# Moving one norm matmul a few instructions later, fetching kept outputs by quarters, and placing four output tiles at earlier steps

## The chip, the cores and the metric

The kernel runs on all eight cores of one Trainium2 chip. Each core computes one element of the batch, with no traffic between cores. The metric is the device time in microseconds (us) of the slowest core; lower is better.

The engines are called PE (TensorE; its weight loads are a separate track, PEld), ACT (ScalarE), DVE (VectorE), POOL (GpSimd) and SP (SyncE, which here only issues transfers). Each runs its own program in order and waits on semaphores where it needs another engine's result.

## The reference, cut to what matters

For one batch element, x is 2048 tokens by 1024 channels. Two layers run one after the other, each as x <- x + gate * Mixer(RMSNorm(x) * (1 + scale) + shift). Layer 0 is a gated causal convolution; the change does not touch it. Layer 1 is dilated window attention:

```python
proj = h @ w_in                       # three groups of q, k, v for 16 heads of 64, and z
for g, (window, dilation) in enumerate(((128, 1), (512, 4), (2048, 16))):
    q = rms_norm(q, q_norm[g]); k = rms_norm(k, k_norm[g])
    o_g, lse_g = dilated_window_group(q, k, v, window, dilation, slopes)
wts = softmax(stack(lses))            # merge of the groups, per head
o = sum(wts[..., None] * stack(outs))
return (o * silu(z)) @ w_out          # 2048 x 1024 by 1024 x 1024
```

## The kernel before, in words

**Layer 1, the step loop.** Two heads are handled at a time, so there are eight head pairs hp = 0..7. For each pair the projections are a list ITEMS of NI = 40 items of kinds k, q, v and z, each one quarter r of the tokens (512 tokens): items 0 to 11 are group 0, items 12 to 17 groups 1 and 2 of quarter 0, items 18 to 21 the four z items, then (k, q, v) of groups 1 and 2 for quarters 1, 2 and 3 (items 22 to 27, 28 to 33, 34 to 39). One global step t projects item t % 40 of pair t // 40. All engines go through the same STEPS = 338 steps, of which the first 320 have an item.

Attention lags behind. A pair has NP = 40 packs of scores; step t computes pack t - 13 (LAG = 13) in `scores` (L665), ACT takes its exponential in `exp_scores` (L895), DVE multiplies by a mask one step later (L1224 to L1234), and PE adds the weighted values of pack t - 16 in `values` (L682, L691). `values` is called only for packs from NP0 = 16 on; the first of each three also does the 16 small matmuls of group 0 (L682). After each third pack ACT makes the denominators in `denominators` (L906, L908) and DVE the gated output in `gated` (L1243, L1250), which ends in the tile uT.

**The norm of a query.** For a q item at step t, ACT squares the projection (`square`, L870), one step later PE sums the squares over the head with one matmul by a matrix of ones (`norm_sum`, L583), ACT makes the reciprocal root of it (`rstd`, L847 and L850), and DVE scales the query (`scale`, L1176) two steps after the item. The z items go through ACT in pairs (`gate`, L876) with a Silu, whose function table isn't that of the exponential.

**Order of PE in one step:** project, norm_sum of step t - 1's q item, key_norms (L594), scores, values, turn (transposes), out_nearly.

**Kept outputs.** uT of the pairs 0 to 6 is stored to DRAM by SP in four quarters per pair (L388). When the projections no longer need the tile hT, all seven are read back into it (L393). The last pair's uT stays where it is. The weights of the output matrix (wo1, eight parts) are loaded by POOL in the last pair, each part into the slot of a projection weight once its last item is done (L1435); the eighth follows item 38.

**The output stage.** 32 tiles n (128 tokens by 512 channels), each the sum of eight matmuls of 512 columns (L699), one for each pair. NEARLY = 5 of the tiles are begun within the last steps by `out_nearly`, with the seven pairs that are kept, and after the loop receive only the eighth matmul; tiles 5 to 31 have all eight after the loop. Tile n uses bank n % 8; `take` makes PE wait for the bank's last reader. For bank 0 that is `scale` of the last query. DVE multiplies by the gate and adds x (L1290, L1295), and SP stores y.

The last rows of `out_nearly` in step order, before:

```python
FIRST_OUT = STEPS - 2 * NEARLY + 1          # 329: tiles 0..4 at steps 329, 331, 333, 335, 337
```

Of the kernel before, what the change touches and what calls it, by code (L numbers as in the profile page):

```python
# [74 lines left out]
def rem(q):  # L75
    return q // 4 + 4 * (q % 4)
# [34 lines left out]
ITEMS = [(kind, 0, r) for r in range(4) for kind in "kqv"]  # L111
# [3 lines left out]
NI = len(ITEMS)  # L115
# [43 lines left out]
    ITEM_BANK[_it] = _b  # L159
NORM_BANK = {it + 1: ITEM_BANK[it] for it in TRIPLES}  # L160

NREG = 3
STEPS = 8 * NI + LAG + 5


NEARLY = 5
FIRST_OUT = STEPS - 2 * NEARLY + 1


def item_at(t):  # L170

    return divmod(t, NI) if 0 <= t < 8 * NI else None


def ring_before(hp, r):

    return divmod(4 * hp + r - NREG, 4)

# [11 lines left out]
def build():  # L190
    nc = bass.Bass("TRN2", target_bir_lowering=False, dynamic_dma_scratch_size=4096)
    sem = {n: nc.alloc_semaphore(n) for n in SEMS}
# [11 lines left out]
    em_in = [nc.alloc_semaphore(f"em_in{i}") for i in range(2)]  # L204
    w1_in = [nc.alloc_semaphore(f"w1_in{i}") for i in range(len(WTILES))]
    uT_out = [nc.alloc_semaphore(f"uT_out{i}") for i in range(4)]
    uT_in = [nc.alloc_semaphore(f"uT_in{i}") for i in range(7)]

    def dram(name, shape, kind="ExternalInput"):
        return nc.dram_tensor(name, list(shape), F32, kind=kind).ap()  # L210
# [16 lines left out]
    uT_d = nc.dram_tensor("uT_keep", [7, 128, S], BF16, kind="Internal").ap()  # L227
# [5 lines left out]
    hT = nc.alloc_sbuf_tensor("hT", [128, 8, S], BF16)  # L233
# [94 lines left out]
    sdt = ar.alloc([512], F32)  # L328
    qr = {(g, h): ar.alloc([NREG, 512], BF16) for g in (1, 2) for h in range(2)}
    kr = {g: ar.alloc([NREG, 512], BF16) for g in (1, 2)}  # L330
    rk0 = ar.alloc([16, 2], F32)
    rkr = {(g, n): ar.alloc([4, 2], F32) for g in (1, 2) for n in range(NREG)}
    lnk = ar.alloc([2, 32], F32)
# [21 lines left out]
    def sp_program(e):  # L355
        e.dma_start(out=vecs[:, :], in_=vecs_d).then_inc(sem["vecs_in"], 16)
        e.dma_start(out=cT[:, :], in_=cT_d).then_inc(sem["cT_in"], 16)
        for tt in range(NT):
            e.dma_start(out=xs[:, tt, :], in_=x_c[rem(tt)]).then_inc(xy_moved[tt], 16)  # L359

        for n in range(34):
            cc, r = divmod(n, 4)
            if n < 32:
                e.wait_ge(sem["u"], n + 1)
                e.dma_start(out=u_d[cc, 4 * r:4 * r + 4].rearrange("q c i -> c q i"), in_=ub[:, 4 * r:4 * r + 4, :]
                            ).then_inc(u_moved[r], 16)
            if n == 3:
                e.dma_start(out=cbias, in_=cbias_d.broadcast_to([128, D])).then_inc(sem["cbias_in"], 16)
            if n in (16, 18, 20, 22):
                l, half = divmod((n - 16) // 2, 2)  # L370
                e.dma_start(out=gate_rep[:, l, half * 512:half * 512 + 512],
                            in_=gateb_d[0:1, l * D + half * 512:l * D + half * 512 + 512].broadcast_to([128, 512])
                            ).then_inc(gbias_in[2 * l + half], 16)
            cb = READ_AT.get(n)
            if cb is not None:
                if cb >= 2:
                    e.wait_ge(sem["conv_mm"], 4 * (cb - 1))
                elif cb == 0:
                    e.wait_ge(sem["pad"], 2)
                for k in range(4):  # L380
                    e.wait_ge(u_moved[k], 16 * (cb + 1))
                e.dma_start(out=uph[cb % 2][:, :, 2:130], in_=u_d[cb].rearrange("q (a g) i -> (q a) g i", a=8)
                            ).then_inc(uph_in[cb % 2], 16)

        for hp in range(7):
            for r in range(4):
                e.wait_ge(sem["uT"], 8 * hp + 2 * r + 2)
                e.dma_start(out=uT_d[hp][:, r * 512:(r + 1) * 512], in_=uT[:, r * 512:(r + 1) * 512]).then_inc(uT_out[r], 16)  # L388
        e.wait_ge(sem["item_mm"], 8 * NI)
        for r in range(4):  # L390
            e.wait_ge(uT_out[r], 112)
        for hp in range(7):
            e.dma_start(out=hT[:, hp, :], in_=uT_d[hp]).then_inc(uT_in[hp], 16)  # L393
        for tt in range(NT):
            e.wait_ge(sem["x_add"], 32 + 2 * (tt + 1))
            e.dma_start(out=y_c[rem(tt)], in_=xs[:, tt, :]).then_inc(xy_moved[tt], 16)
        for tt in range(NT):
            e.wait_ge(xy_moved[tt], 32)


    def pe_program(e):
        hold = {b: None for b in range(8)}

        def take(b, s_, n):

            if hold[b] is not None:
                e.wait_ge(*hold[b])
            hold[b] = (sem[s_], n)
# [154 lines left out]
        for n in range(TAIL):  # L563
# [8 lines left out]
            t4, k = divmod(n - TURN_LAG, 8)  # L572
# [4 lines left out]
        def norm_sum(t):  # L577
            hp, it = divmod(t, NI)
            n = 12 * hp + Q_BEFORE[it]
            e.wait_ge(sem["sq"], n + 1)  # L580
            b = NORM_BANK[it]
            take(b, "ln_q", n + 1)
            e.matmul(banks[b][:, :], lhsT=bdones, rhs=sqt[:, :], start=True, stop=True).then_inc(sem["nrm_mm"], 1)  # L583
# [14 lines left out]
        def is_kind(t, kind):  # L598
            at = item_at(t)
            return at is not None and ITEMS[at[1]][0] == kind  # L600
# [42 lines left out]
        def scores(hp, a):  # L643
# [8 lines left out]
            for kb, ncol, off in jobs:  # L652
                if g == 0:
                    keys, queries, o = k0, q0[h][:, :], kb * 128
                else:
                    n = (4 * hp + r) % NREG
                    keys, queries, o = kr[g][:, n, :], qr[g, h][:, n, :], (kb % 4) * 128
# [10 lines left out]
        def values(hp, a):  # L668
            h, g, r, jobs = PACKS[a]
            u = 2 * r + h  # L670
            bank = banks[6 + u % 2]
            n = NU * hp + a - NP0
            e.wait_ge(sem["pmask"], NP * hp + a + 1)
            if (a - NP0) % 3 == 0:
                e.wait_ge(sem["v"], 12 * hp + max(V_DONE[0, 3], V_DONE[1, r], V_DONE[2, r]))
                if hp == 0:
                    e.wait_ge(sem["v_ones"], 3)
                take(6 + u % 2, "onum", 8 * hp + u + 1)
                for kb in range(16):
                    nb = 2 if kb < 15 else 1  # L680
                    p_ = P0[h][:, kb * 256 + 32 * nb * r:kb * 256 + 32 * nb * (r + 1)].rearrange("p (j l) -> p j l", j=4)
                    e.matmul(bank[:, :].rearrange("p (j i) -> p j i", j=4)[:, :, 8 * kb:8 * (kb + nb)],  # L682
                             lhsT=Vt[0][:, kb, 64 * h:64 * h + 128], rhs=p_,
                             start=(kb == 0), stop=False, skip_group_check=True)
            for kb, ncol, off in jobs:
                j = kb % 4
                p_, out = PT[n % 4][:, off:off + ncol], bank[:, 128 * j:128 * j + 128]
                if g == 1:
                    p_ = p_.rearrange("p (j i) -> p j i", j=4)
                    out = bank[:, :].rearrange("p (j i) -> p j i", j=4)[:, :, 32 * j:32 * j + ncol // 4]  # L690
                mm = e.matmul(out, lhsT=Vt[g][:, kb, 64 * h:64 * h + 128], rhs=p_,  # L691
                              start=False, stop=False, skip_group_check=True)
            mm.then_inc(sem["pv_mm"], 1)
# [8 lines left out]

        def out_nearly(n):
            if n == 0:
                for kc in range(7):
                    e.wait_ge(uT_in[kc], 16)
                e.wait_ge(sem["wo1_in"], 128)
            take(n % 8, "og", 32 + n + 1)
            out_part(n, range(7))

        for t in range(STEPS):
            if item_at(t):
                project(t)
            if t in LATER_1:
                later(LATER_1[t], 5)
            if 0 <= t - LAST_TURN < 4:
                transposes(1, 3, xn1, (2 * (t - LAST_TURN), 2 * (t - LAST_TURN) + 1))
            if is_kind(t - 1, "q"):
                norm_sum(t - 1)
            if is_kind(t - 3, "k") and ITEMS[(t - 3) % NI][1:] in KNORMS:  # L720
                key_norms(t - 3)
            if pack_at(t - LAG):
                scores(*pack_at(t - LAG))
            at = pack_at(t - LAG - 3)
            if at and at[1] >= NP0:
                values(*at)
            if item_at(t) and 0 <= t % NI - TURN0 < 4:
                turn(t // NI, t % NI - TURN0)
            k, odd = divmod(t - FIRST_OUT, 2)
            if 0 <= k < NEARLY and not odd:  # L730
                out_nearly(k)

        e.wait_ge(sem["uT"], 64)
        for n in range(32):
            if n < NEARLY:
                mm = out_part(n, (7,))
            else:
                take(n % 8, "og", 32 + n + 1)
                mm = out_part(n, range(8))
            mm.then_inc(sem["out_mm"], 1)  # L740
# [811 lines left out]
```

## Time and profile before

| what | value |
|---|---|
| time before, median of 3 runs | 1194.72 us (1193.24 to 1195.62) |
| the profiled execution, its own time | 1194.52 us |
| its span, core 5, the slowest | 1192.8 us |
| spans of the other cores | 1177.6 to 1189.5 us |
| PE busy | 1101.9 us, 92% of the span |
| DVE, ACT, POOL busy | 838.4, 742.9, 260.3 us |
| step loop of layer 1 (first L583 to the end of the last L699 of the loop) | about 373 to 1139.6 us |
| output stage after the loop | 1139.9 to 1187.7 us |

The profile is of one execution. Times in its rows are counted from the first instruction of the core; between the span (1192.8) and the execution's own time (1194.52) lie 1.7 us. A busy share says little by itself: the question for a change is which wait ends last in the stretch that it touches.

### The profile page before, as it was taken

How to read it: one execution, taken by the hardware profiler on the slowest of the kernel's cores; microseconds unless marked ns; L12 is line 12 of the kernel's file. 1: busy time of each engine (PE TensorE's matmuls, PEld its weight loads, DVE VectorE, ACT ScalarE, POOL GpSimd, SP SyncE). 2: the span in 40 equal slices, each digit the busy share in tenths (PEclk: the TensorE clock that was granted, in tenths of full speed). 3: DMA queues.
4: the chain of work that ended last, by engine and by line, in shares of the span. 5: the costliest groups of instructions: out<-in, count | busy, mean ns of one | idle time of the engine just before them, and what ended most of it. 6: DMA issues, size and time to landing. Idle time of an engine off the chain costs nothing.

```text
span 1192.8 us, 29010 instructions; the slowest of 8 cores (1177.6 to 1192.8 us)
## 1 busy us (share of the span) xinstructions
PE 1101.9 (92%) x9633; PEld 673.7 (56%) x9633; DVE 838.4 (70%) x1386; ACT 742.9 (62%) x1600; POOL 260.3 (22%) x291
## 2 busy tenths in 40 slices
PE   1289998999998999999999999999999999999898
PEld 1244554556554566656666656567566566666543
DVE  2444777954896658867867768867867867876686
ACT  4321111244664588888887887887887887887810
POOL 2303344310233312212112112212111211111100
PEclk9779999999999999999999999999999999999799
DMA  9927687285304503213213113211221130320533
GB/s 227 212 51 140 115 143 139 41 141 84 60 1 76 102 10 59 39 27 59 37 28 59 37 28 54 42 28 30 45 48 28 37 59 12 54 42 5 161 124 159
DMA packets 66238, 84.86 MB, mean 71 GB/s; under 512 B 37296, under 2 KB 42032, under 8 KB 66096
## 3 DMA queue, kind: packets, MB, share of 16 engines
q0 software_dynamic: 22032, 48.87, 25.9%
q1 hardware_dynamic: 44064, 34.14, 9.9%
q8 instruction: 84, 1.38, 0.5%
q14 instruction: 58, 0.48, 0.1%
HBM read 115.60 MB, written 16.25 MB: 111 GB/s over the span
## 4 chain that ended last, share of the span: by engine, by line
PE 80%; DMA 7%; ACT 3%; issue 3%; DVE 3%; SPq 1%; POOL 1%; DVEq 0%; ACTq 0%; POOLq 0%
PE bank L630 36%; PE bank L617 8%; PE bank L485 8%; PE bank L665 6%; PE bank L699 4%; PE bank L691 3%; DMA xs<-x 3%; PE bank L546 3%; PE bank L682 2%; PE bank L533 2%; DMA arena<-ada_w 2%; PE bank L583 2%; SPq L359 1%; DMA conv_in<-arena 1%; PE bank L502 1%
## 5 line engine op out<-in xcount | busy, mean ns | idle before, releaser
L630 PE MATMUL bank<-hT,arena 128*128 128x512 bf16 x2048 | 484.2, 380 | 0.5 <-ACT arena L847 0.5
L630 PEld LDWEIGHTS bank<-hT,arena 128*128 128x128 bf16 x2048 | 192.9, 98 | 187.3 <-issue 2.5
L895 ACT ACTIVATE arena<-bank,arena 128x256 bf16<-128x256 f32 (+1 forms) x768 | 276.1, 423 | 18.7 <-PE bank L665 17.4
L1176 DVE SCALAR_TENSOR_TENSOR arena<-bank,gq,arena 128x512 bf16<-128x512 f32 x192 | 208.5, 1128 | 84.9 <-ACT arena L850 84.1
L1418 POOL TENSOR_TENSOR arena<-arena 128x512 bf16<-128x512 bf16 x96 | 99.6, 1039 | 491.5 <-DVE arena L1200 491.5
L485 PE MATMUL bank<-hT,arena 128*128 128x512 bf16 x512 | 118.7, 389 | 7.2 <-ACT hT L790 4.7
L617 PE MATMUL bank<-arena,hT 128*128 128x128 bf16 x2048 | 124.7, 219 | 0.0
L665 PE MATMUL bank<-arena 128*128 128x256 bf16 (+1 forms) x768 | 119.6, 251 | 4.2 <-ACT arena L895 3.7
L617 PEld LDWEIGHTS bank<-arena,hT 128*128 128x128 bf16 x2048 | 119.9, 106 | 3.0 <-issue 1.9
L1228 DVE TENSOR_TENSOR arena<-arena 128x512 bf16<-128x512 bf16 x176 | 83.6, 475 | 51.4 <-ACT arena L895 50.3
L847 ACT ACTIVATE arena<-bank,epsb 128x512 f32<-128x512 f32 x96 | 66.0, 687 | 79.2 <-PE bank L583 78.4
L665 PEld LDWEIGHTS bank<-arena 128*128 128x128 bf16 x768 | 64.6, 98 | 54.9 <-issue 6.8
L485 PEld LDWEIGHTS bank<-hT,arena 128*128 128x128 bf16 x512 | 50.0, 100 | 66.1 <-issue 13.8
L803 ACT ACTIVATE arena<-bank 128x512 f32<-128x512 f32 x32 | 19.1, 597 | 106.9 <-PE bank L485 96.3
L870 ACT ACTIVATE arena<-bank 128x512 bf16<-128x512 f32 x96 | 57.3, 597 | 24.2 <-PE bank L630 22.7
L691 PE MATMUL bank<-arena 128*128 128x128 bf16 (+1 forms) x512 | 71.3, 242 | 0.1
L1200 DVE CAST arena<-bank 128x512 bf16<-128x512 f32 x96 | 66.0, 687 | 0.0
L850 ACT ACTIVATE arena<-arena 128x512 f32<-128x512 f32 x96 | 60.4, 629 | 8.8
L1376 POOL DMA_DIRECT2D arena<-w x80 | 43.7, 549 | 85.8 <-PE bank L630 64.5
L546 PE MATMUL bank<-arena 128*128 128x512 bf16 x256 | 59.8, 379 | 1.3 <-DVE arena L1128 1.3
L461 PE MATMUL bank<-cstb,arena 128*128 128x128 bf16 x128 | 14.1, 310 | 50.3 <-POOL arena L1316 50.3
L533 PE MATMUL bank<-hT,arena 128*128 128x512 bf16 x256 | 59.2, 379 | 1.3 <-DVE arena L1036 1.3
(119 smaller groups left out, 1530.3 us busy)
## 6 DMA issues: line engine op xcount, KB each, us to landing
arena<-w POOLq DMA_DIRECT2D x80, 256.0 KB, 5.1
arena<-ada_w POOLq DMA_DIRECT2D x24, 512.0 KB, 8.5
xs<-x SPq DMA_DIRECT2D x16, 512.0 KB, 19.2
y<-xs SPq DMA_DIRECT2D x16, 512.0 KB, 2.6
arena<-w POOLq DMA_DIRECT2D x8, 512.0 KB, 9.8
conv_in<-arena SPq DMA_DIRECT2D x32, 128.0 KB, 5.7
arena<-conv_in SPq DMA_DIRECT2D x8, 512.0 KB, 6.1
arena<-wo POOLq DMA_DIRECT2D x16, 256.0 KB, 6.1
```

Of the source, the lines that this page charges most:

```text
L485: mm = e.matmul(banks[b][:, :], lhsT=wsl[cc % 2][:, dc, 128 * half:128 * half + 128], rhs=hT[:, dc, r * 512:(r + 1) * 512], start=(dc == 0 ...
L533: mm = e.matmul(banks[n % 4][:, :], lhsT=zsl0[cc][:, dc, :], rhs=hT[:, dc, t4 * 512:(t4 + 1) * 512], start=(dc == 0), stop=(dc == 7))
L546: mm = e.matmul(banks[pb][:, :], lhsT=gt(t4, kc)[:, tt % 4 * 128:tt % 4 * 128 + 128], rhs=wo0s[:, kc, (n % 2) * 512:(n % 2 + 1) * 512], st ...
L617: mm = e.matmul(banks[b][:, blk * 128:(blk + 1) * 128], lhsT=hT[:, dc, 512 * r + first:512 * r + last:by], rhs=w[:, dc, :], start=(dc == 0 ...
L630: mm = e.matmul(banks[b][:, :], lhsT=w[:, dc, :], rhs=hT[:, dc, r * 512:(r + 1) * 512], start=(dc == 0), stop=(dc == 7))
L665: mm = e.matmul(out, lhsT=keys[:, o:o + 128], rhs=queries, start=True, stop=True)
L691: mm = e.matmul(out, lhsT=Vt[g][:, kb, 64 * h:64 * h + 128], rhs=p_, start=False, stop=False, skip_group_check=True)
L847: e.activation(out=sdt[:, :], in_=banks[NORM_BANK[it]][:, :], func=AF.Ln, scale=1.0 / 64, bias=epsb[:, 0:1]).then_inc(sem["ln_q"], 1)
L895: x = e.activation(out=dst[:, off:off + ncol], in_=banks[4 + a % 2][:, off:off + ncol], func=AF.Exp, scale=rk)
L1176: a = e.scalar_tensor_tensor(out=dst.rearrange("p (j i) -> p j i", j=4), in0=banks[ITEM_BANK[it]][:, :].rearrange("p (i j) -> p j i", j=4) ...
L1228: e.tensor_tensor(out=pt, in0=pt, in1=em[:, None, :].broadcast_to([128, 2, 256]), op=ALU.mult).then_inc(sem["pmask"], 1)
L1418: e.tensor_tensor(out=dst, in0=src, in1=src, op=ALU.mult).then_inc(sem["ksq"], 1)
```

## The change

Three things are edited.

- The norm matmul of one q item of each pair, the first q item behind the z items (LATE_NORM, item 23), is issued later in its step: behind the calls of key_norms, scores and values instead of ahead of them.
- The kept outputs are read back by quarters of the tokens: 28 transfers of 128 KB instead of 7 of 512 KB. Quarter r waits for the last item of the last pair that reads this quarter of hT (LAST_USE: items 18, 27, 33 and 39 done), instead of all waiting for the end of the projections. PE waits for a quarter before its first tile that needs it.
- Output tiles 0 to 3 are begun at steps 321, 324, 327 and 330 instead of 329, 331, 333 and 335; tile 4 stays at step 337.

```diff
+LATE_NORM = [it for it, (kind, _, _) in enumerate(ITEMS) if kind == "q" and it > ITEMS.index(("z", 0, 3))][0]
-FIRST_OUT = STEPS - 2 * NEARLY + 1
+OUT_AT = {8 * NI + 1 + 3 * k: k for k in range(4)}
+OUT_AT[STEPS - 1] = 4
+LAST_USE = [max(it for it, (_, _, r_) in enumerate(ITEMS) if r_ == r) + 1 for r in range(4)]
...
-        e.wait_ge(sem["item_mm"], 8 * NI)
         for r in range(4):
+            e.wait_ge(sem["item_mm"], 7 * NI + LAST_USE[r])
             e.wait_ge(uT_out[r], 112)
-        for hp in range(7):
-            e.dma_start(out=hT[:, hp, :], in_=uT_d[hp]).then_inc(uT_in[hp], 16)
+            for hp in range(7):
+                e.dma_start(out=hT[:, hp, r * 512:(r + 1) * 512], in_=uT_d[hp][:, r * 512:(r + 1) * 512]).then_inc(uT_in[r], 16)
...
         def out_nearly(n):
             if n == 0:
-                for kc in range(7):
-                    e.wait_ge(uT_in[kc], 16)
+                e.wait_ge(uT_in[0], 112)
                 e.wait_ge(sem["wo1_in"], 128)
...
-            if is_kind(t - 1, "q"):
+            late = (t - 1) % NI == LATE_NORM
+            if is_kind(t - 1, "q") and not late:
                 norm_sum(t - 1)
...
                 values(*at)
+            if is_kind(t - 1, "q") and late:
+                norm_sum(t - 1)
...
-            k, odd = divmod(t - FIRST_OUT, 2)
-            if 0 <= k < NEARLY and not odd:
-                out_nearly(k)
+            if t in OUT_AT:
+                out_nearly(OUT_AT[t])
...
             else:
+                if n % 8 == 0:
+                    e.wait_ge(uT_in[n // 8], 112)
                 take(n % 8, "og", 32 + n + 1)
                 mm = out_part(n, range(8))
```

## Rows read from the trace of the kernel before

**Rows 1.** The page: the chain that ended last, shares of the span.

```profile
PE 80%; DMA 7%; ACT 3%; issue 3%; DVE 3%; SPq 1%; POOL 1%; DVEq 0%; ACTq 0%; POOLq 0%
```

**Rows 2.** PE's waits from 420 to 1112 us: us in total, times, longest.

```profile
PE bank L583 <- ACT arena L870: 10.3, 8, 1.3
```

**Rows 3.** Timeline of PE, core 5, one such wait: start, us, then the instructions.

```profile
799.68 0.38 PE L583 MATMUL bank<-arena,cstb 128*128 128x512 bf16 x1 [1.29 <-ACT arena L870]
799.90 0.38 PE L665 MATMUL bank<-arena 128*128 128x256 bf16 x2
800.12 1.24 PE L630 MATMUL bank<-hT,arena 128*128 128x512 bf16 x5
```

**Rows 4.** Timeline of ACT, core 5, the same stretch.

```profile
798.83 0.60 ACT L870 ACTIVATE arena<-bank 128x512 bf16<-128x512 f32 x1
```

**Rows 5.** Timeline of PE, core 5, from the last items to the output stage.

```profile
1115.75 0.33 PE L665 MATMUL bank<-arena 128*128 128x256 bf16 x2 [0.41 <-ACT arena L895]
...
1127.54 3.14 PE L699 MATMUL bank<-arena,hT 128*128 128x512 bf16 x7
...
1131.91 1.67 PE L699 MATMUL bank<-arena,hT 128*128 128x512 bf16 x7
1133.42 0.39 PE L665 MATMUL bank<-arena 128*128 128x128 bf16 x4
...
1139.88 1.24 PE L699 MATMUL bank<-arena 128*128 128x512 bf16 x5 [0.24 <-DVE arena L1250]
```

**Rows 6.** Timeline of ACT, core 5, the same stretch.

```profile
1115.63 0.59 ACT L906 ACTIVATE arena<-bank 64x512 f32<-64x512 f32 x1
...
1131.21 1.58 ACT L895 ACTIVATE arena<-bank,arena 128x256 bf16<-128x256 f32 x4 [1.60 <-PE bank L665]
1133.96 1.14 ACT L895 ACTIVATE arena<-bank,arena 128x128 bf16<-128x128 f32 x4 [1.17 <-PE bank L665]
```

**Rows 7.** Timeline of DVE, core 5: the last query scaled.

```profile
1113.57 2.15 DVE L1176 SCALAR_TENSOR_TENSOR arena<-bank,gq,arena 128x512 bf16<-128x512 f32 x2 [0.86 <-ACT arena L850]
```

**Rows 8.** Timeline of ACT on core 1: three packs and their denominators, then a later exponential.

```profile
1114.02 0.59 ACT L906 ACTIVATE arena<-bank 64x512 f32<-64x512 f32 x1
...
1115.35 2.66 ACT L895 ACTIVATE arena<-bank,arena 128x256 bf16<-128x256 f32 x8
1118.04 0.60 ACT L906 ACTIVATE arena<-bank 64x512 f32<-64x512 f32 x1
...
1123.59 1.58 ACT L895 ACTIVATE arena<-bank,arena 128x256 bf16<-128x256 f32 x4 [0.22 <-PE bank L665]
```

**Rows 9.** Timeline of PE on core 1.

```profile
1117.80 0.61 PE L682 MATMUL bank<-arena 128*128 128x64 bf16 x16 [0.47 <-DVE arena L1234]
...
1118.48 0.33 PE L665 MATMUL bank<-arena 128*128 128x256 bf16 x2
...
1123.06 0.38 PE L665 MATMUL bank<-arena 128*128 128x256 bf16 x2
```

**Rows 10.** Busy time by stretch on core 5: length, PE, PEld, DVE, ACT, POOL, granted clock, DMA.

```profile
1112.00:1117.00 5.00, 2.85 (x38) 1.62 (x36) 3.52 (x6) 4.68 (x13) 0.00 (x0) 1.00 0.95 204
1117.00:1131.00 14.00, 11.39 (x85) 7.17 (x86) 8.61 (x20) 11.45 (x30) 0.00 (x0) 0.51 0.52 211
```

**Rows 11.** The same columns on core 1.

```profile
1112.50:1116.00 3.50, 3.11 (x32) 2.05 (x29) 2.10 (x6) 3.27 (x10) 0.00 (x0) 0.51 0.99 404
1116.00:1121.50 5.50, 2.76 (x40) 1.99 (x40) 3.87 (x11) 5.25 (x16) 0.00 (x0) 1.00 0.59 238
```

**Rows 12.** The eighth weight part (core 5), its landing, and the longest landing on any core (core 2).

```profile
L1435 POOL DMA_DIRECT2D arena<-wo x1: 591/591/591, 1110.6 to 1110.6; - x1
DMA to landing us min/median/max: 3.7/3.7/3.7
...
DMA to landing us min/median/max: 8.4/8.4/8.4
```

**Rows 13.** Issues of the kept outputs' stores: KB each, median us to landing.

```profile
uT_keep<-arena SPq DMA_DIRECT2D x28, 128.0 KB, 4.4
```

More of the change, by code:

```diff
@@ L206, in build @@
     uT_out = [nc.alloc_semaphore(f"uT_out{i}") for i in range(4)]
-    uT_in = [nc.alloc_semaphore(f"uT_in{i}") for i in range(7)]
+    uT_in = [nc.alloc_semaphore(f"uT_in{i}") for i in range(4)]
     def dram(name, shape, kind="ExternalInput"):
```

## The prediction

> **What bounds the kernel now.** I first read the chain that ended last: PE has 80% of it [rows 1]. So the first question is where PE is idle, and which of those times the change can fill. PE's waits over the eight head pairs name one only: `norm_sum` waits for ACT's Square eight times, 1.3 us each, 10.3 us together [rows 2]. Then I read the timelines of PE and ACT from the last items to the output stage, where the steps have no projection left. There ACT paces the loop: three packs of exponentials and one pair of denominators take 4.03 us, ACT without a gap (1114.02 to 1118.04 on core 1) [rows 8], while PE has holes; from 1112 to 1117 us it is busy for 2.85 of 5 us [rows 10]. Last I read the granted clock by stretch. On core 5 it falls to the lower level (1.2 GHz) after that stretch and stays there to 1131 [rows 10]. Its first early tile therefore takes 3.14 us instead of 1.51 (1131.91 to 1133.42, where the next matmul starts) [rows 5], and ACT waits 1.60 and 1.17 us for scores queued behind tiles [rows 6]. The loop ends, and the output stage begins at 1139.88, after a wait of only 0.24 us for uT [rows 5].
>
> **The norm matmul.** LATE_NORM is item 23, so the move is in step 24 of each pair. Scores are there for pack 24 - 13 = 11, `values` would be for pack 24 - 16 = 8, which is below NP0 and isn't called, and key_norms has no k item at step 21. So the norm passes only the two matmuls of one pack's scores. They cost 0.22 us (799.90 to 800.12) [rows 3] and now stand behind the 1.29 us wait. Can they run inside it? They need the bank that pack 9's exponential frees. ACT runs in order and issues that exponential ahead of the Square that starts at 798.83 [rows 4], so the bank is free more than half a us before the norm starts at 799.68 [rows 3]. The norm itself isn't later, since its wait is for ACT, and ACT's reciprocal root behind it isn't either. The next projection starts 0.22 us sooner. Eight pairs: 8 x 0.216 = **-1.7 us**. The rest of each wait, about 1.07 us, stays: it comes from the function tables of the z gates. A loss is excluded short of the scores being unready; a gain beyond 0.22 each would need ACT to be sooner, and nothing there changes.
>
> **The fetch.** SP issues 28 transfers instead of 7. Before, all wait for item 39. Now 21 of them go during the last pair's items, beside PE work at full rate. The nearest row for one of 128 KB is the store: 4.4 us to landing [rows 13]. Quarter 0 starts behind item 18 of the last pair, more than 60 us ahead of the first tile. Quarter 3 starts at about 1112 and is needed by tile 24, at about 1172. Even seven times 4.4 us in single file, 31 us, is hidden. The stores of pair 6 stand ahead on SP's queue, but are done by then. I take 0; the far bound is also 0 unless the transfers slow the weight part below.
>
> **Tile 0 at step 321.** It waits for three things. The quarter is there. Bank 0 waits for the last query's `scale`, which ends at 1113.57 + 2.15 = 1115.72 [rows 7]. The eighth weight part is issued at 1110.6 and lands 3.7 us later, 1114.3 [rows 12], though that tile doesn't use it. So tile 0 starts at about 1115.8 and ends at 1117.3. Queued behind it on PE are scores of pack 29, before at 1115.75 [rows 5]. A score matmul's start is 0.53 us ahead of its exponential (1123.06 to 1123.59) [rows 8, 9], so that exponential can start at 1117.85. ACT, which begins the denominators at 1115.63 [rows 6], is free for it at 1115.63 + 1.33 + 0.73 = 1117.69. Late by 0.16 (1.33 is a pair of denominators, 1114.02 to 1115.35 [rows 8]; 0.73 one pack's exponentials).
>
> **Tiles 1 to 3**, at the higher clock. The first weighted values of a new unit start 3.78 us after the denominators begin (1114.02 to 1117.80) and take 0.68 [rows 8, 9]; tile 1.51; exponential 0.53 after: 6.5 us. ACT would be ready at 4.03 + 2.06 = 6.09 us, plus the lateness that it already has. Step by step this gives late by about 0.18, 0.24 and 0.18. The last exponential ends at 1115.63 + 3 x 4.03 + 3.99 + 0.76 = 1132.5, where it now ends at 1133.96 + 1.14 = 1135.10 [rows 6]: -2.6. The closing part (values, two pairs of denominators, two gated products) is 4.78 us now; without tile 2 ahead of the last values it loses 0.1. **Loop: -2.7 us** on core 5.
>
> **The clock ahead of the output stage.** Only tile 4 is left at step 337, so PE ends it about 2.4 us behind the last exponential and uT comes 4.7 behind: PE is idle for some 2.3 us where it now waits 0.24. Where PE had long holes the clock fell [rows 10]; where it was busy half the time in short pieces, 2.76 of 5.5 us, it held [rows 11]. One idle of 2.3 us is nearer to the first. A fall lasts as on core 1, 3.5 us [rows 11], and costs half of it: **+1.7 us**. Bounds 0 and 3.1 (it begins inside the idle time and a second stretch follows).
>
> A rule of the Trainium skill speaks against the tail too. In rows 11 half-busy PE kept the higher clock, and by that the loop gives its 2.7. "TensorE: Matmul & The Clock Gate", section "A second HAM failure mode: psum-queue depth-cycling", holds that frequent small idle times of PE between groups of matmuls make its clock swing between the two levels. By that rule a tile of the loop would run at the lower one, and the loop would give 2.7 - 1.6 = 1.1.
>
> **Sum.** -1.7 - 2.7 + 1.7 = -2.7. Against the profiled execution: 1194.5 - 2.7 = 1191.8. That execution is 0.2 below the median, so **1192.0**.
>
> **Rivals.**
> 1. *The clock holds ahead of the output stage.* For it: the loop is now denser. Against it: 2.3 us without a matmul. -1.7 - 2.7 = -4.4: 1190.3.
> 2. *The clock falls within the loop as well*, PE being idle at 1112 to 1115 as before [rows 10], where the first tile comes only at 1115.8. One tile at 3.14 instead of 1.51: -2.7 + 1.6 = -1.1: 1193.6. A core whose clock mostly held before would look like this too, its loop having less to win (core 1 about 1 us).
> 3. *The norm's move does nothing*, because the scores aren't ready in the wait or ACT takes the time back at the next norm: -1.0: 1193.7.
> 4. *Slower: tile 0 waits for the weight part it doesn't need.* The longest landing of such a part on any core is 8.4 us [rows 12]; here 1110.6 + 8.4 = 1119.0, so PE stands 3.2 us with scores and values behind it, the clock falls, tiles 0 and 1 run at half (2 x 1.6), and the output stage pays its 1.7: -1.7 - 2.7 + 3.2 + 3.2 + 1.7 = +3.7: 1198.4. It decides for slower once the part lands later than about 1117.7. Against it: on this core the eighth part landed in 3.7 us with the whole fetch beside it, and now only a quarter of the fetch is.
>
> **How the numbers follow.** Forecast 0.45, rival 1 0.2, rival 2 0.22, rival 3 0.07, rival 4 0.06. A change of 0.2% (2.4 us) is about what a measurement of this kernel can tell from none, that is 1192.3. The forecast lies just past that bound, so I give it 0.3 of its 0.45 as faster, all of rival 1, and 0.05 of rivals 2 and 3: faster 0.55, same 0.4, slower 0.05. The range 1189.8 to 1194.0 takes in rivals 1 to 3 and leaves out rival 4 and the second half of the clock's bound.
>
> **What would show it.** The waits of L583 for L870 fall from 1.29 to about 1.07 us, eight times, with L665 ahead of them. The first L699 starts within half a us of the end of the last L1176, instead of 11.8 us behind it (1115.72 to 1127.54), with 1.5 us a tile; ACT's exponentials run with gaps of some 0.2 us; the last one ends about 16.8 us behind that L1176 instead of 19.4. Between the last L699 of the loop and the five closing matmuls there are 2.3 us, and the first tiles behind them take 3 us if the clock falls. A first L699 that waits for a transfer, or 3 us tiles within the loop, would make the prediction wrong.

## The result, and the profile after

The changed kernel takes 1189.74 us (median of 10 runs) against 1193.98 us: the ratio is 0.9962, with a 95% interval of 0.9947 to 0.9977. Timed again beside the last experiments below, the ratio was 0.9975 (0.9953 to 0.9997). So it is faster, by 0.38% and 0.25%. The prediction was 1192.0 us and faster by 0.23%; the first result lies 0.06 us below its range and 0.6 us below the time of its first rival. The base moved as well: the prediction stood on 1194.72 us (three executions), and the ten now on record have 1193.98, so the same 2.7 us from there would have given 1191.3. The profiled execution took 1191.88 us, its slowest core (core 0) 1190.2 us.

Lines have moved: `norm_sum` is L587, scores L669, values L686 and L695, projections L634 and L621, output tiles L703; on ACT the Square is L877, the logarithm of the root L854, the exponentials L902 and the denominators L913.

First PE's waits, 420 to 1115 us, core 0. They answer to [rows 2].

```profile
PE bank L669 <- ACT arena L902: 5.9, 9, 0.7
PE bank L587 <- ACT arena L877: 1.8, 8, 0.2
```

The wait has split in two. Eight of the nine waits of scores, 5.5 us together, are new: PE now comes to them before the bank is free. The timeline of PE shows one such place (it answers to [rows 3]):

```profile
797.70 1.95 PE L621 MATMUL bank<-arena,hT 128*128 128x128 bf16 x32
800.34 0.38 PE L669 MATMUL bank<-arena 128*128 128x256 bf16 x2 [0.69 <-ACT arena L902]
800.94 0.38 PE L587 MATMUL bank<-arena,cstb 128*128 128x512 bf16 x1 [0.22 <-ACT arena L877]
801.15 1.89 PE L634 MATMUL bank<-hT,arena 128*128 128x512 bf16 x8
```

From the start of item 24 to that of item 25 are 3.45 us, where it was 3.67 (796.45 to 800.12). That is the 0.22 us of the two score matmuls. The rest of the wait is what the function tables cost: ACT loads one ahead of the exponential that frees the bank (`ACT_TABLE_LOAD`, 798.06, 1.28 us), the last of four around the two pairs of z gates. The loop from the first to the last norm takes 733.1 us on the core with the least, where that was 734.8.

Then the timeline of PE from the last norm (1111.81) on, only the output tiles. It answers to [rows 5].

```profile
1115.53 1.67 PE L703 MATMUL bank<-arena,hT 128*128 128x512 bf16 x7
1117.04 0.33 PE L669 MATMUL bank<-arena 128*128 128x256 bf16 x2
...
1120.32 1.67 PE L703 MATMUL bank<-arena,hT 128*128 128x512 bf16 x7
...
1124.48 1.67 PE L703 MATMUL bank<-arena,hT 128*128 128x512 bf16 x7
...
1128.65 1.67 PE L703 MATMUL bank<-arena,hT 128*128 128x512 bf16 x7
...
1133.49 1.67 PE L703 MATMUL bank<-arena,hT 128*128 128x512 bf16 x7
1137.26 1.24 PE L703 MATMUL bank<-arena 128*128 128x512 bf16 x5 [2.10 <-DVE arena L1257]
1138.34 1.67 PE L703 MATMUL bank<-arena,hT 128*128 128x512 bf16 x7
```

All five tiles run at the higher clock. The output stage begins after 2.10 us of idle time, and its tiles are at the higher clock too: 1.67, not 3.1. From 1117.33 on, ACT (it answers to [rows 6]) is gapless up to its last exponentials but for one place:

```profile
1117.33 2.66 ACT L902 ACTIVATE arena<-bank,arena 128x256 bf16<-128x256 f32 x8
1120.02 0.59 ACT L913 ACTIVATE arena<-bank 64x512 f32<-64x512 f32 x1
...
1121.35 2.73 ACT L902 ACTIVATE arena<-bank,arena 128x256 bf16<-128x256 f32 x8
...
1126.76 1.77 ACT L902 ACTIVATE arena<-bank,arena 128x256 bf16<-128x256 f32 x6 [0.48 <-PE bank L695]
...
1129.88 2.66 ACT L902 ACTIVATE arena<-bank,arena 128x256 bf16<-128x256 f32 x8
1132.57 0.59 ACT L913 ACTIVATE arena<-bank 64x512 f32<-64x512 f32 x1
```

The granted clock by stretch, core 0 (start and end, length, busy PE, PEld, DVE, ACT, POOL, clock, DMA share, GB/s), answers to [rows 10]:

```profile
1113.00:1118.00 5.00, 3.87 (x43) 2.39 (x43) 3.49 (x7) 4.67 (x14) 0.00 (x0) 1.00 0.79 221
1118.00:1132.60 14.60, 11.72 (x132) 7.32 (x133) 9.15 (x23) 13.47 (x38) 0.00 (x0) 1.00 0.01 3
1132.60:1137.30 4.70, 2.60 (x32) 1.51 (x29) 3.18 (x5) 2.41 (x4) 0.00 (x0) 1.00 0.00 0
```

Core 7 of the same execution is the one core whose clock fell. Its timeline of PE at the head of the output stage:

```profile
1132.87 1.24 PE L703 MATMUL bank<-arena 128*128 128x512 bf16 x5 [2.10 <-DVE arena L1257]
1133.95 3.07 PE L703 MATMUL bank<-arena,hT 128*128 128x512 bf16 x7
1136.81 0.63 PE L703 MATMUL bank<-arena 128*128 128x512 bf16 x1
1137.23 1.80 PE L703 MATMUL bank<-arena,hT 128*128 128x512 bf16 x7
```

The fetch's row (KB each, median us to landing), for which the prediction took 4.4 us; its first transfer is issued at 1064.6, 51 us ahead of the first tile and not more than 60, and its last at 1115.2:

```profile
hT<-uT_keep SPq DMA_DIRECT2D x28, 128.0 KB, 3.0
```

**How the experiments are read.** A core's first norm starts anywhere from 361 to 382 us, so the slowest core's time swings by more than a tail edit is worth. Each profile is therefore cut, on all eight cores, into three pieces: *loop* (from the first to the last norm, taken at its weight load, since two cores of each profile lack a part of their matmul records), *tail* (from there to the five closing matmuls; four or six of them where that many tiles are early), and *output* (from there to PE's last matmul). The pieces are good to about 0.1 us. Before: loop 734.8 to 735.9 us on seven cores and 738.9 on one; tail 26.5 to 28.5, mean 27.9; output 47.86 on all eight. After: loop 733.1 to 734.4 on seven and 737.8 on one; tail 25.5 to 25.7, mean 25.6; output 47.6 to 47.9 on seven and 49.55 on core 7. The ratios go by executions in which no die was disturbed; the median of 1189.74 us counts two disturbed ones (without them it is about 1189.0), and the profile of e8 fell in such an execution, so its pieces are read from cores 4 to 7 alone.

### The profile page after: what moved, and what is told of

It is laid out like the page before. It is cut to its first block, busy times and chain, and to the rows that moved or that the text cites. A ratio compares the mean times of both kernels' runs of the same rounds, so it can differ in the third digit from the quotient of the medians.

```text
span 1190.2 us, 29031 instructions; the slowest of 8 cores (1173.9 to 1190.2 us)
## 1 busy us (share of the span) xinstructions
PE 1098.8 (92%) x9633; PEld 670.7 (56%) x9633; DVE 837.7 (70%) x1386; ACT 742.9 (62%) x1600; POOL 260.8 (22%) x291
## 3 DMA queue, kind: packets, MB, share of 16 engines
q0 software_dynamic: 22032, 48.87, 26.3%
## 4 chain that ended last, share of the span: by engine, by line
PE 79%; DMA 7%; ACT 3%; issue 3%; DVE 3%; SPq 2%; POOL 1%; DVEq 0%; ACTq 0%; POOLq 0%
PE bank L634 36%; PE bank L621 8%; PE bank L489 8%; PE bank L669 6%; PE bank L703 4%; DMA xs<-x 3%; PE bank L695 3%; PE bank L550 3%; PE bank L537 2%; PE bank L686 2%; DMA arena<-ada_w 2%; PE bank L587 2%; ACT arena L902 1%; DMA conv_in<-arena 1%; SPq L363 1%
## 5 line engine op out<-in xcount | busy, mean ns | idle before, releaser
L634 PE MATMUL bank<-hT,arena 128*128 128x512 bf16 x2048 | 484.0, 379 | 0.5 <-ACT arena L854 0.5
L634 PEld LDWEIGHTS bank<-hT,arena 128*128 128x128 bf16 x2048 | 192.7, 98 | 187.5 <-issue 2.2
L902 ACT ACTIVATE arena<-bank,arena 128x256 bf16<-128x256 f32 (+1 forms) x768 | 276.0, 423 | 15.9 <-PE bank L669 13.9
L1183 DVE SCALAR_TENSOR_TENSOR arena<-bank,gq,arena 128x512 bf16<-128x512 f32 x192 | 208.6, 1128 | 83.1 <-ACT arena L857 82.4
L669 PE MATMUL bank<-arena 128*128 128x256 bf16 (+1 forms) x768 | 117.9, 248 | 8.2 <-ACT arena L902 7.7
L621 PE MATMUL bank<-arena,hT 128*128 128x128 bf16 x2048 | 124.7, 219 | 0.0
L621 PEld LDWEIGHTS bank<-arena,hT 128*128 128x128 bf16 x2048 | 119.9, 106 | 3.0 <-issue 1.9
L1235 DVE TENSOR_TENSOR arena<-arena 128x512 bf16<-128x512 bf16 x176 | 85.5, 486 | 48.7 <-ACT arena L902 47.6
L854 ACT ACTIVATE arena<-bank,epsb 128x512 f32<-128x512 f32 x96 | 66.0, 687 | 79.0 <-PE bank L587 78.2
L669 PEld LDWEIGHTS bank<-arena 128*128 128x128 bf16 x768 | 63.3, 97 | 59.4 <-issue 11.2
L877 ACT ACTIVATE arena<-bank 128x512 bf16<-128x512 f32 x96 | 57.4, 597 | 22.4 <-PE bank L634 21.0
L695 PE MATMUL bank<-arena 128*128 128x128 bf16 (+1 forms) x512 | 69.6, 238 | 0.0
L1207 DVE CAST arena<-bank 128x512 bf16<-128x512 f32 x96 | 65.9, 686 | 0.0
L1043 DVE TENSOR_TENSOR arena<-bank,arena 128x512 bf16<-128x512 f32 x32 | 22.0, 688 | 52.9 <-ACT arena L810 49.8
```

Source lines behind the costliest of these rows:

```text
L621: mm = e.matmul(banks[b][:, blk * 128:(blk + 1) * 128], lhsT=hT[:, dc, 512 * r + first:512 * r + last:by], rhs=w[:, dc, :], start=(dc == 0 ...
L634: mm = e.matmul(banks[b][:, :], lhsT=w[:, dc, :], rhs=hT[:, dc, r * 512:(r + 1) * 512], start=(dc == 0), stop=(dc == 7))
L669: mm = e.matmul(out, lhsT=keys[:, o:o + 128], rhs=queries, start=True, stop=True)
L854: e.activation(out=sdt[:, :], in_=banks[NORM_BANK[it]][:, :], func=AF.Ln, scale=1.0 / 64, bias=epsb[:, 0:1]).then_inc(sem["ln_q"], 1)
L902: x = e.activation(out=dst[:, off:off + ncol], in_=banks[4 + a % 2][:, off:off + ncol], func=AF.Exp, scale=rk)
L1183: a = e.scalar_tensor_tensor(out=dst.rearrange("p (j i) -> p j i", j=4), in0=banks[ITEM_BANK[it]][:, :].rearrange("p (i j) -> p j i", j=4) ...
```

## The experiments

| run | what is in it | ratio (95% interval) | loop, least | tail, mean | output, and cores with a fallen clock in it |
|---|---|---|---|---|---|
| e1 | norm moved only | 0.9980 (0.9966 to 0.9993) | 733.0 | 27.7 | 47.86; 0 |
| e2 | tail only | 0.9989 (0.9978 to 0.9999) | 734.9 | 25.6 | 47.9; 6 at 49.3 to 49.6 |
| e3 | tiles at old steps | 0.9967 (0.9954 to 0.9979) | 733.0 | 27.3 | 47.86; 0 |
| e4 | tiles three steps later | 0.9973 (0.9961 to 0.9985) | 733.0 | 27.8 | 47.86; 0 |
| e5, e6 | changed kernel, two more profiles | one run each | 733.1, 733.0 | 25.6, 25.8 | 47.9; 1 and 2 at 49.3 to 49.6 |
| e7 | four early tiles | 0.9994 (0.9976 to 1.0012) | 733.0 | 25.7 | 51.0 to 51.9; 8 |
| e8 | six early tiles | 0.9948 (0.9930 to 0.9967) | 733.1 | 25.5 | 46.35; 0 |
| e9, e10 | tail only, two more profiles | one run each | 734.8, 734.8 | 25.6, 25.6 | 47.9; 5 and 5 at 49.2 to 49.6 |
| e11 | norm one step later | 1.0029 (1.0013 to 1.0045) | 739.6 | 25.5 | 47.9; 0 |
| e12 | e11, six tiles, own semaphore | 0.9998 (0.9979 to 1.0017) | 739.4 | 25.6 | 46.35; 0 |
| e13, e14 | changed kernel, one norm twice | one run each | 734.8, 734.8 | 25.6, 25.6 | 47.9; 6 and 2 at 49.2 to 49.6 |
| e15 | six tiles, own semaphore | 0.9950 (0.9934 to 0.9966) | 733.0 | 25.6 | 46.35; 0 |
| e16 | changed kernel, timed again | 0.9975 (0.9953 to 0.9997) | 733.0 | 25.5 | 47.9; 4 at 49.3 to 49.6 |

Ratios are against the kernel before on the same chip.

**e1: the norm alone.** The kernel before, with

```diff
...
-            if is_kind(t - 1, "q"):
+            late = (t - 1) % NI == LATE_NORM
+            if is_kind(t - 1, "q") and not late:
                 norm_sum(t - 1)
...
+            if is_kind(t - 1, "q") and late:
+                norm_sum(t - 1)
```

> The kernel before with the norm's move alone. Theory A (the parts add up, each worth what the trace of the changed kernel shows): the eight stalls before the norm shrink by one pack's scores, the loop from the first to the last norm goes from 735.0 to about 733.2 us on the cores without a late start, nothing else moves, -1.8 us in all, 0.15%. Rival B (the move does nothing of its own; the gain came from the tail): loop 735.0 us, 0.0. Forecast of the prediction: -1.7.

The loop is 733.0 us, -1.8. The tail stays long, and the clock falls in it as before. The whole gained 0.20%, 2.4 us. Theory A holds, rival B falls.

**e2, e9, e10: the tail alone.** The changed kernel with

```diff
-            late = (t - 1) % NI == LATE_NORM
+            late = False
```

> The changed kernel with the norm put back where it was; fetch by quarters and the early tiles stay. Theory A: loop 735.0 us as before, from the last norm to the output stage 25.5 us instead of 26.6 to 28.5, output stage 47.9 us on most cores and 49.6 where the clock falls in the idle time ahead of it; -2.4 to -2.9 us in all. Rival B: the whole 4.3 us. Rival C (the prediction's term: the clock falls ahead of the output stage on most cores, and the changed kernel's profile was a lucky one): output stage 49.6 us on five or more of the eight cores, and only about -1 us.

Loop as before, tail 25.6: that much is theory A. But the clock fell ahead of the output stage on six of eight cores. Its row at the head of that stage, core 2:

```profile
1135.28 2.29 PE L703 MATMUL bank<-arena 128*128 128x512 bf16 x5 [2.15 <-DVE arena L1257]
1137.36 2.31 PE L703 MATMUL bank<-arena,hT 128*128 128x512 bf16 x7
```

That was rival C, the prediction's own term, and the 1.3 us gained fits it. It called for more profiles of both kernels.

> The kernel with the tail's edits alone (norm where it was before), one more look. Its first profile had the clock fall ahead of the output stage on six of eight cores; the changed kernel had it on 4 of 24 in three looks. Theory F (chance of the moment at which the idle time comes): one to four cores here. Theory H (with the norm in its old place the clock falls more easily): five or more. Tail 25.5 us by both.

> The same kernel, a third look. Theory F: one to four cores with an output stage of 49.3 to 49.6 us. Theory H: five or more.

Five cores and five: 16 of 24 for the tail alone.

**e3: the fetch by quarters with the tiles at their old steps.**

```diff
-OUT_AT = {8 * NI + 1 + 3 * k: k for k in range(4)}
-OUT_AT[STEPS - 1] = 4
+OUT_AT = {STEPS - 2 * NEARLY + 1 + 2 * k: k for k in range(5)}
```

> The changed kernel (norm moved, fetch by quarters) with the five tiles at their old steps 329, 331, 333, 335, 337. Theory A (the steps of the tiles make the tail's gain, not the fetch): the clock falls in the holes of 320 to 328 as before, tail 26.5 to 28.5 us, against the kernel before only the norm's -1.8 us. Rival D (the fetch itself held PE up or slowed the steps beside it, since it moved 3.7 MB in the same 12 us in which the steps ran): tail 1 us or more shorter than before, -3 us in all.

The tail is 26.3 to 28.2 us, mean 27.3 against 27.7 in e1. Tile 0 starts 15.3 to 16.0 us behind the last norm instead of 16.0 to 16.3 in e1, and the clock falls in the holes on all eight, between 4 and 9 us behind the last norm. So the fetch gives at most 0.4 us of the tail's 2.3; the steps of the tiles give the rest. The whole gained 3.9 us in five executions, more than the pieces (2.4), but its interval reaches to 2.5. It doesn't bear out rival D, whose 1 us in the tail isn't there.

**e4: the four tiles three steps later.**

```diff
-OUT_AT = {8 * NI + 1 + 3 * k: k for k in range(4)}
+OUT_AT = {8 * NI + 4 + 3 * k: k for k in range(4)}
```

> The changed kernel with tiles 0 to 3 one group of three steps later (324, 327, 330, 333; tile 4 at 337 as before). The tile at 321 is then missing from the first hole. Theory A (the first tile keeps the clock up): the clock falls within 6 us of the last norm on most cores, a tile or two take 3 us or 2.5, tail about 27 us, 1.5 us worse than the changed kernel. Rival E (the clock falls for another reason or costs nothing, and only the count of tiles in ACT's slack matters): all tiles at 1.67 us, tail within 0.5 us of 25.5, but for tile 3 which then stands ahead of the last values (some 0.5 to 1 us).

Without the tile at 321 the clock falls on every core, 4 to 9 us behind the last norm and so ahead of the first tile or at its start. The first tile pays, as on core 1:

```profile
1106.50 2.85 PE L703 MATMUL bank<-arena,hT 128*128 128x512 bf16 x7
...
1111.57 1.67 PE L703 MATMUL bank<-arena,hT 128*128 128x512 bf16 x7
...
1115.79 1.67 PE L703 MATMUL bank<-arena,hT 128*128 128x512 bf16 x7
```

First tiles take 1.8 to 2.9 us, and the tail is 27.8 us, 2.2 more than the changed kernel's. The core whose first tile took 1.83 us, since its clock was back soon after the tile began, has 27.0, and those with 2.8 have 28.0. From that I estimate 0.8 us of the mean for the clock in the first tile and some 1.4 us for the places, tile 3 standing ahead of the last values; on that core too the clock had been down for over 3 us among the short matmuls, so the split isn't shown. Theory A has the clock's fall and the direction right, and a part like rival E's seems to be there too. That the whole was 0.27% faster, like the changed kernel in its second timing, shows how little the whole-kernel ratio tells of 2 us.

**e5, e6, e16: the changed kernel again.**

> The changed kernel itself, one more look. In its first profile the output stage took 47.9 us on seven cores and 49.6 on one; with the norm put back it took 49.3 to 49.6 on six of eight. Theory F (whether the clock falls in the 2.1 us of idle time is chance, from core to core and execution to execution, and the first profile was a lucky one): this look has between two and seven cores at 49.3 to 49.6 us. Theory H (the moved norm or its timing keeps the clock up): at most one core. Tail 25.5 us on all cores by both.

> The changed kernel itself, a third look, for the same question. Theory F: two to seven cores with an output stage of 49.3 to 49.6 us, another number than in the second look; the three looks together about half of 24. Theory H: at most one core.

> The changed kernel, timed beside the previous one on the same chip. Loop 733.2, tail 25.5, output stage 47.9 us on six or seven cores; 0.3 to 0.45% faster than the kernel before. A ratio near 0.998 would say that the first measurement was on the fast side of the prediction's 2.7 us.

With the first profile, these are 1, 1, 2 and 4 of eight cores, 8 of 32. The slowest core, which sets the time, was among them in one of the four profiles (e16). In e6 one more thing shows, on core 3. The last norm there is at 1097.6:

```profile
1102.38 3.15 PE L703 MATMUL bank<-arena,hT 128*128 128x512 bf16 x7 [0.91 <-DMA arena<-wo]
```

Tile 0 waited 0.91 us for the weight part that it doesn't use, the clock fell, and this core's tail was 27.4 us instead of 25.5. That is the prediction's rival 4, at 2 us instead of 3.2 + 3.2, on one core of 32. The wait itself is more frequent: on five of the 32 cores tile 0 started up to 1.1 us later than on the others, each time 0.2 to 0.4 us behind the landing of that part (cores 0, 3, 5 and 6 of e6, core 1 of e16). On core 0 of e6 the wait was 0.90 us, and the tile still took 1.67.

**e7: four early tiles**, so more idle time ahead of the output stage.

```diff
-NEARLY = 5
+NEARLY = 4
...
-OUT_AT[STEPS - 1] = 4
```

> The changed kernel without tile 4 among the early ones, so that PE is idle for 3.6 us instead of 2.1 ahead of the output stage, which has seven matmuls more (1.5 us). Theory F (the longer PE is idle there, the more cores lose the clock, and each loses the 1.7 us of a short stretch): the clock falls on all or nearly all cores, output stage 51.1 us and on some up to 52; tail 25.5. Rival G (the clock's fall at this place has nothing to do with the length of the idle time): output stage 49.4 us on as many cores as had 47.9 before.

The idle time is 3.6 us, and the clock falls on all eight cores. Core 2:

```profile
1134.58 1.87 PE L702 MATMUL bank<-arena 128*128 128x512 bf16 x4 [3.60 <-DVE arena L1256]
1136.24 2.52 PE L702 MATMUL bank<-arena,hT 128*128 128x512 bf16 x7
```

Output is 51.0 to 51.9 us where 47.86 + 1.51 = 49.4 would be the work at the higher clock: 1.6 to 2.5 us lost on every core. Theory F holds, at a price that on six cores is 2.1 us or more and not 1.7; rival G falls. On core 0 tile 0 waited for the weight part as in e6 (0.89 us) and took 3.12 us.

**e8: six early tiles**, so almost no idle time there.

```diff
-NEARLY = 5
+NEARLY = 6
...
-OUT_AT[STEPS - 1] = 4
+OUT_AT[STEPS - 2] = 4
+OUT_AT[STEPS - 1] = 5
```

> The changed kernel with a sixth early tile: tile 4 at step 336 and tile 5 at 337, both in the idle time ahead of the output stage. PE is then idle for 0.6 us there. Theory F: the clock falls on no core, output stage 47.86 - 1.51 = 46.35 us on all eight, so 1.5 us sooner on every core than the changed kernel at its best and 3.2 us sooner where that lost the clock; tail 25.5. Rival G: 46.35 us on some and 48.0 on others. If DVE, which then starts with six tiles at once, becomes the bound of the output stage, it is 47 us or more with waits for the banks.

Core 5, the head of the output stage:

```profile
1130.73 3.19 PE L704 MATMUL bank<-arena,hT 128*128 128x512 bf16 x14
1134.50 1.46 PE L704 MATMUL bank<-arena 128*128 128x512 bf16 x6 [0.59 <-DVE arena L1258]
1135.79 1.67 PE L704 MATMUL bank<-arena,hT 128*128 128x512 bf16 x7
```

Output 46.35 us on each of the four cores read, to the hundredth what was expected. DVE isn't the bound. 0.52% faster than before.

**e11: the norm one step later still**, behind the projection of item 25.

```diff
-            if is_kind(t - 1, "q") and late:
-                norm_sum(t - 1)
...
+            if is_kind(t - 2, "q") and (t - 2) % NI == LATE_NORM:
+                norm_sum(t - 2)
```

> The changed kernel with the late norm one step later still, behind the projection of item 25, so that 1.73 us of PE work stand in the wait instead of 0.22. The wait that is left, 0.91 us a pair, is then covered; the norm comes about 0.6 us later than now, and with it ACT's reciprocal root and the bank that item 26 needs. Theory A: the loop gets 0.4 to 0.9 us shorter for each pair, 3 to 7 us in all, 733.2 to 726 to 730 us. Rival I (item 26 waits for its bank, which ACT frees behind the norm, and gives the gain back): loop 733 us or longer, with a new wait of L634 for L854 of about 0.9 us, eight times.

Slower, and by more than the rival said: loop 739.6 us, +6.5. PE's waits on core 2, 420 to 1110 us:

```profile
PE bank L669 <- ACT arena L902: 5.5, 8, 0.7
PE bank L634 <- ACT arena L854: 3.9, 8, 0.7
PE bank L587 <- DVE arena L1207: 1.2, 7, 0.2
```

The wait of the moved norm is gone, but item 26 now waits for its bank (L854), and the norm of item 26 waits for a copy on DVE that comes late behind the query's scaling (L1207). Short idle times between groups don't all show as waits, so the starts say more. One pair on core 1 against one of the changed kernel: from item 24 to item 25 PE takes 2.86 us instead of 3.45, from 25 to 26 3.09 instead of 2.05, from 26 to 27 the same, from 27 to 28 2.55 instead of 2.23. That is +0.77 us a pair, 6.2 of the 6.5. The norm is at the head of a chain through ACT and DVE to the next item's bank, and PE's idle time ahead of it is cheaper than its lateness.

**e12: e11 with six tiles and a semaphore of its own for the eighth weight part.**

> The version to which the runs point: the changed kernel with the norm behind item 25's projection, six early tiles, and a semaphore of its own for the eighth weight part, so that tile 0 waits only for the seven that it uses. Expected of the parts: loop 726 to 730 us if the norm's further move works (733 if it doesn't), tile 0 at 3.8 us behind the last norm on every core with no wait for a transfer of weights, tail 25.5 us, output stage 46.35 us on all cores: 4.5 to 8 us below the changed kernel, and 1.5 to 2.5 if the norm gives nothing.

The norm takes back what the tiles give: 739.4 and 46.35 us, no change as a whole. Tile 0 starts 3.7 to 3.8 us behind the last norm on all eight cores.

**e13, e14: is it the norm's place, or the loop's length?** The changed kernel with

```diff
+            if it == 26:
+                e.matmul(banks[b][:, :], lhsT=bdones, rhs=sqt[:, :], start=True, stop=True)
             e.matmul(banks[b][:, :], lhsT=bdones, rhs=sqt[:, :], start=True, stop=True).then_inc(sem["nrm_mm"], 1)
```

> The changed kernel with one norm matmul a pair issued twice (item 26, where PE doesn't wait): 0.22 us a pair, so the loop goes back from 733.2 to about 734.9 us while the late norm stays moved. Theory M (the moment at which the idle time comes decides whether the clock falls, and the loop's length sets that moment): four or more cores with an output stage of 49.2 to 49.6 us, as with the norm put back (16 of 24). Theory H (the moved norm itself keeps the clock): at most two cores, as in the changed kernel (4 of 24).

> The same kernel again. Theory M: four or more cores of eight with the longer output stage; theory H: at most two. If the two looks differ widely, the moment is also set by chance, and neither is shown.

Six cores, then two. The two profiles of one kernel differ as much as two kernels do. Theory H's "at most two" is contradicted by the first, theory M's "four or more" by the second. What is shown is that behind an idle time of 2.1 us the clock falls on some cores and not on others, in numbers that change between executions of the same kernel.

**e15: the version to which the runs point.** e8 with a semaphore of its own for the eighth weight part:

```diff
-                e.wait_ge(sem["wo1_in"], 128)
+                e.wait_ge(sem["wo1_in"], 112)
...
         e.wait_ge(sem["uT"], 64)
+        e.wait_ge(sem["wo1_last"], 16)
...
-wo1_d[kc * 128:(kc + 1) * 128, :]).then_inc(sem["wo1_in"], 16)
+wo1_d[kc * 128:(kc + 1) * 128, :]).then_inc(sem["wo1_in" if kc < 7 else "wo1_last"], 16)
```

> The changed kernel with six early tiles (steps 321, 324, 327, 330, 336, 337) and a semaphore of its own for the eighth weight part, so that tile 0 waits only for the seven that it uses. Tile 0 at 3.8 us behind the last norm on all cores, tail 25.5, idle 0.6 and no fall of the clock, output stage 46.35 us on all eight cores: 1.5 us below the changed kernel on each core that kept its clock, 3.2 below on each that lost it. Rival: no difference that can be measured, the slowest core being set by its loads at the start.

Tile 0 starts 3.7 to 3.8 us behind the last norm on all eight cores, as in e12, with no wait for the weight part. Output is 46.35 us on all eight, and the kernel is 0.50% faster than the kernel before. The changed kernel beside it on the same chip has 0.25%. The intervals overlap (0.9934 to 0.9966, 0.9953 to 0.9997); by the pieces e15 is ahead by 1.5 us on each core and by 3.2 where the other lost its clock.

## Why the prediction was wrong

**The norm's move, -1.7 us: right.** It passed the scores of one pack and nothing else, 0.22 us a pair, and the loop gave 1.8 (e1). The scores' bank was free some 0.6 us ahead of the norm, as said. The rest of the wait stayed, 0.69 + 0.22 = 0.91 us by its rows; but most of it now stands ahead of the scores, so the sign I had named, L583 waiting 1.07 us, wasn't seen as put (the norm's own wait is 0.22).

**The fetch, 0: right**, with at most 0.4 us in its favour (e3). No PE wait for a quarter showed.

**Tile 0 at 1115.8: the reason was wrong, the cost small.** The kernel's description ahead of the prediction, and the prediction with it, say that bank 0's last reader is the scaling of the last query. It isn't: the last triple of items has its query in bank 2, and bank 0 was last read for item 35. So tile 0 started at 1115.53, right behind the values, while L1183 still ran to 1116.1. The lateness of 0.16 us that I gave this tile didn't come: ACT's first eight exponentials ran in 2.66 us.

**Loop at the higher clock, -2.7 us: right.** Tail 25.5 us on the slowest core against 28.5 of before is -3.0; the mean over the cores is -2.3 (27.9 to 25.6), since on cores 1 and 2 the clock was back before the first tile in the kernel before (tails 26.5 and 26.7). The tile at step 321 is what keeps the clock up: without it the clock was down before any other tile came (e3, e4). How much of the 2.3 us is the clock, and how much comes from the tiles standing where ACT was the slower engine anyway, is not separated.

**The rule on small idle times.** In the kernel before, the clock held over one stretch of half-busy PE on core 1 [rows 11] and fell behind another on core 5 [rows 10]. "TensorE: Matmul & The Clock Gate" of the Trainium skill, section "A second HAM failure mode: psum-queue depth-cycling", has it swing where PE is often idle for short times between groups of matmuls; with the tile at 321 the trace doesn't agree (clock 1.00 from 1113 to 1137, and no slow tile on 31 of 32 cores), without it (e3, e4) it does, on all cores.

**The clock ahead of the output stage, +1.7 us: this step failed.** Its mechanism and its price are real: one fall costs 49.55 - 47.86 = 1.69 us. But I took it as what happens on the core that counts, because "one idle of 2.3 us is nearer to the first" of two rows. In four profiles of the changed kernel it happened on 8 of 32 cores, so the term is 1.69 x 8 / 32 = +0.4 us on average. The sum is then -1.8 - 2.3 + 0.4 = -3.7 us, or 0.31%, which both measured intervals hold. The two rows that I compared are of stretches with many short matmul groups; neither showed a single idle time behind and ahead of dense work. Rows of that kind came only with the experiments: 0 of 20 cores at 0.6 to 0.8 us of idle time (e8, e12, e15), 0 of 8 at 1.75 (e4), 8 of 32 at 2.1 to 2.4 in the changed kernel, 24 of 40 at 2.1 to 2.5 in variants with the same tail and the loop at its old length (e2, e9, e10, e13, e14), 0 of 8 at 2.1 in e11 with the loop 6.5 us longer, and 8 of 8 at 3.6 (e7).

**The range** should have reached to 1189.5 or below: rival 1's own time was 1190.3, half a us inside the low end, with nothing left for the spread of a median (0.15% either way here) or for a base that moves by 0.7 us. Nor did the range leave out the second half of the clock's bound, though it says so: 1194.7 - 4.4 + 3.1 = 1193.4 lies in it.

**Rival 4** exists in small: waits of 0.1 to 0.9 us on five of 32 cores, and a 3.15 us tile on one of them. Beside the recorded 1.67 us of a tile at the higher clock it costs 1.5 us and not 1.6.

**Left open:** what sets on how many cores the clock falls at 2.1 us of idle time. Neither the norm's place nor the loop's length was shown to (e13, e14), though the counts of the kernels differ (8 of 32, 16 of 24 with the norm in its old place, 0 of 8 in e11). That the changed kernel's first profile had one such core and not four, as e16 has, was luck as far as the runs show.

## What to carry to other kernels

When a change fills idle time of PE, look for where it makes new idle time, and price the clock there by rows of the same shape; if there are none, give the term its chance and not its full price. Work that can go anywhere belongs first where it keeps the clock up ahead of a dense stage, and the amount should be enough to close the gap: one more early tile was worth 1.5 us on each core and 3.2 where the clock had fallen, 1.9 on average, as much as the moved tiles gave (2.3 - 0.4). A wait ahead of a short matmul at the head of a long chain is worth only what can be put in front without making that matmul later.

## What the runs showed of the hardware that was not expected

- The granted clock fell behind a single idle time of 2.1 us on between none and three quarters of the cores, differently in executions of one kernel, and behind 3.6 us on all of them. It cost about 1.7 us each time at the shorter idle time, and 1.6 to 2.5 at the longer one.
- 28 transfers of 128 KB from DRAM, issued in four bursts of seven over 51 us, landed in 3.0 us (median), where seven of 512 KB issued together had taken 8.6.
- Behind an idle time of 0.9 us ahead of tile 0, in a stretch of short matmul groups, the clock fell on one core of e6 (tile of 3.15 us) and one of e7 (3.12), and not on another of e6 (1.67).
